# The last residual add of an encoder layer: two engines or one, and the order of the loads

**Trace summary.** The page is one execution under the profiler, slowest core; times in us unless marked ns, Lnnn a source line. Parts: engine busy times, 40 slices in busy tenths (PEclk is TensorE's granted clock), DMA queues, the critical chain, the costliest instruction groups (busy, mean ns, idle before and its releaser), DMA issues.

```text
span 2554.2 us, 31372 instructions
## 1 busy us (share of the span) xinstructions
PE 2346.0 (92%) x11118; PEld 1855.7 (73%) x11118; DVE 1552.0 (61%) x1750; ACT 1223.7 (48%) x1398; POOL 299.2 (12%) x174
## 2 busy tenths in 40 slices
PE   8999999899999999999997599999999999999990
PEld 8888688567889998887886476666666666666660
DVE  4232576554336543226344588888888888888865
ACT  5111333453333432225232376776666766777651
POOL 0000000000000000000000112222222222223212
PEclk9999999999999999999998799999999999999995
DMA  5333133103325553332224499999999999999975
GB/s 195 94 95 99 42 99 99 50 26 143 113 91 156 174 182 123 99 99 87 75 82 165 146 392 399 411 403 403 397 397 397 411 402 396 395 410 404 402 301 219
DMA packets 136989, 579.26 MB, mean 227 GB/s; under 512 B 18088, under 2 KB 20320, under 8 KB 82400
## 3 DMA queue, kind: packets, MB, share of 16 engines
q1 hardware_dynamic: 131808, 561.67, 58.8%
q0 software_dynamic: 5120, 16.79, 2.1%
HBM read 570.01 MB, written 25.17 MB: 233 GB/s over the span
## 4 chain that ended last, share of the span: by engine, by line
PE 59%; DMA 19%; DVE 12%; issue 5%; ACT 4%; POOL 0%; DVEq 0%; SPq 0%; ACTq 0%; POOLq 0%
PE psd L725 36%; DMA e_raw<-in_w_gate_dram 10%; DMA e_raw<-in_w_down_dram 8%; DVE e_lo L2050 5%; PE psx L1114 3%; PE psx L1115 2%; ACT e_hi L1519 2%; PE psd L1142 2%; DVE y_sb L2173 1%; PE psd L1017 1%; PE psd L1018 1%; PE psd L1019 1%; PE psx L1033 1%; PE psx L1032 1%; PE psx L1034 1%
## 5 line engine op out<-in xcount | busy, mean ns | idle before, releaser
L2050 DVE TENSOR_TENSOR e_lo<-e_raw,e_hi 128x2048 fp32r<-128x2048 f32 x320 | 721.0, 2285 | 138.9 <-ACT e_hi L1519 137.5
L1519 ACT ACTIVATE e_hi<-e_raw 128x2048 fp32r<-128x2048 f32 x320 | 602.1, 1912 | 88.5 <-DMA e_raw<-in_w_gate_dram 65.9
L1629 DVE TENSOR_TENSOR w_lo<-w_raw,w_hi 128x1024 fp32r<-128x1024 f32 (+1 forms) x240 | 291.0, 1213 | 554.0 <-ACT w_hi L1192 553.8
L1192 ACT ACTIVATE w_hi<-w_raw 128x1024 fp32r<-128x1024 f32 (+1 forms) x240 | 252.0, 1050 | 681.2 <-PE psd L725 643.2
L1114 PE MATMUL psx<-e_hi,xt_pair 128*128 128x512 f32 x1024 | 430.5, 420 | 67.9 <-DVE e_lo L2050 62.3
L1115 PE MATMUL psx<-e_lo,xt_pair 128*128 128x512 f32 x1024 | 418.3, 408 | 0.0
L1114 PEld LDWEIGHTS psx<-e_hi,xt_pair 128*128 128x128 f32 x1024 | 204.3, 200 | 139.9 <-DVE e_lo L2050 91.8
L660 POOL DMA_INDIRECT y_rows<-y_sb,put_idx x32 | 208.0, 6500 | 592.9 <-DVE y_sb L2173 592.9
L1142 PE MATMUL psd<-e_raw,he 128*128 128x512 f32 x512 | 233.4, 599 | 3.4 <-DVE y_sb L2173 3.4
L1115 PEld LDWEIGHTS psx<-e_lo,xt_pair 128*128 128x128 f32 x1024 | 204.3, 199 | 41.8
L725 PE MATMUL psd<-act_hi,w_hi 128*128 128x512 f32 x576 | 224.2, 389 | 0.0
(11 more groups left out here) (327 smaller groups left out, 3259.6 us busy)
## 6 DMA issues: line engine op xcount, KB each, us to landing
e_raw<-in_w_gate_dram SPq DMA_DIRECT2D x128, 1024.0 KB, 11.2
e_raw<-in_w_up_dram SPq DMA_DIRECT2D x128, 1024.0 KB, 7.8
e_raw<-in_w_down_dram SPq DMA_DIRECT2D x128, 1024.0 KB, 10.1
w_raw<-in_w_in_dram SPq DMA_DIRECT2D x72, 512.0 KB, 3.6
w_raw<-in_w_ckv_dram SPq DMA_DIRECT2D x64, 512.0 KB, 3.7
w_raw<-in_w_out_dram SPq DMA_DIRECT2D x32, 512.0 KB, 3.6
w_raw<-in_w_cq_dram SPq DMA_DIRECT2D x32, 512.0 KB, 3.6
w_raw<-in_w_co_dram SPq DMA_DIRECT2D x32, 512.0 KB, 3.7
```

The lines of the kernel that those rows point to most:

```text
L1192: act.activation(w_hi[j % 2][:, :, 0:w], w_raw[j % 4][:, :, 0:w], ACT.Copy).then_inc(hi_done, 1)
L1519: act.activation(e_hi[n][:, :], raw_at(b, r)[:, :], ACT.Copy).then_inc(e_hi_done, 1)
L1629: dve.tensor_tensor(w_lo[j % 2][:, :, 0:w], w_raw[j % 4][:, :, 0:w], w_hi[j % 2][:, :, 0:w].bitcast(F32), ALU.subtract).then_inc(lo_done, 1)
L2050: dve.tensor_tensor(e_lo[n][:, :], raw_at(b, r)[:, :], e_hi[n][:, :].bitcast(F32), ALU.subtract).then_inc(e_lo_done, 1)
```

**Old kernel.**

- time, median of 3 runs: 2559.45 us (2553.6 to 2560.83)
- profiled execution: its time, its span: 2556.15 us, 2554.2 us
- busy from 2501 to 2554: DVE, GpSimd, ScalarE, TensorE: 32.08, 15.18, 9.77, 0.00 us

**Reference program.**

```python
def rmsnorm(x, g):
    xf = x.astype(jnp.float32)
    y = xf * lax.rsqrt(jnp.mean(xf * xf, axis=-1, keepdims=True) + EPS)
    return (y * g.astype(jnp.float32)).astype(x.dtype)
...
    y_rows = y_rows.reshape(n_rows, D) * row_w[:, None].astype(y_rows.dtype)
    y = jax.ops.segment_sum(y_rows, row_tok, num_segments=N + 1)[:N]   # two expert rows per token
...
    x = x + hier_moe(...)
    return rmsnorm(x, final_norm_g)
```

**Change tried.** DVE adds both expert rows of every tile to the residual, one after the other, and GpSimd adds none. Tile 0's two rows come in two transfers with a semaphore each. The norm's weight is loaded behind tile 1's rows instead of ahead of tile 0's, and DVE waits for it in `finish` instead of ahead of the loop.

```diff
--- before.py
+++ after.py
@@ -315,7 +315,7 @@
         take_copied, put_copied, experts_done = (sem(s) for s in (
             "take_copied", "put_copied", "experts_done"))
         back_land = [sem(f"back_land{t}") for t in range(TT)]
-        f_pair, f_add, f_sq, f_out = (sem(s) for s in ("f_pair", "f_add", "f_sq", "f_out"))
+        back_land_1, f_add, f_sq, f_out = (sem(s) for s in ("back_land_1", "f_add", "f_sq", "f_out"))
         h_store = [sem(f"h_store{r}") for r in range(2)]
         f_store = [sem(f"f_store{r}") for r in range(2)]
 
@@ -570,10 +570,13 @@
                         for r in range(8, 12):
                             down_piece(b + NE, r, e, more=True)
             sp.wait_ge(experts_done, 1)
+            y_of = y_rows.rearrange("(k t p) d -> t p k d", k=2, p=P)
+            sp.dma_start(y_back[0][:, 0, :], y_of[0][:, 0, :]).then_inc(back_land[0], 16)
+            sp.dma_start(y_back[0][:, 1, :], y_of[0][:, 1, :]).then_inc(back_land_1, 16)
+            sp.dma_start(y_back[1][:, :, :], y_of[1]).then_inc(back_land[1], 16)
             sp.dma_start(fin_gain[:, :], final_norm_g.rearrange("(a d) -> a d", a=1).to_broadcast([P, D])).then_inc(gain_land, 16)
-            for t in range(TT):
-                sp.dma_start(y_back[t][:, :, :],
-                             y_rows.rearrange("(k t p) d -> t p k d", k=2, p=P)[t]).then_inc(back_land[t], 16)
+            for t in (2, 3):
+                sp.dma_start(y_back[t][:, :, :], y_of[t]).then_inc(back_land[t], 16)
             for t in range(TT):
                 sp.wait_ge(f_out, t + 1)
                 sp.dma_start(out[0, t * P:(t + 1) * P, :], fin_o[t % 2][:, :]).then_inc(f_store[t % 2], 16)
@@ -683,9 +686,6 @@
             pool.wait_ge(y_store, n_more * 16 + 16 * NE)
             pool.sem_inc(experts_done, 1)
 
-            for t in range(1, TT):
-                pool.wait_ge(back_land[t], 16)
-                pool.tensor_tensor(y_back[t][:, 0, :], y_back[t][:, 0, :], y_back[t][:, 1, :], ALU.add).then_inc(f_pair, 1)
 
         @block.tensor
         def _(pe):
@@ -2217,10 +2217,9 @@
                             e_split(b + NE, r, True)
                         y_add(b + NE)
 
-            dve.wait_ge(gain_land, 16 * 5)
-
             def finish(t):
                 dve.wait_ge(f_sq, t + 1)
+                dve.wait_ge(gain_land, 16 * 5)
                 rstd(t, 1, 1.0 / D)
                 if t >= 2:
                     dve.wait_ge(f_store[t % 2], 16 * (t // 2))
@@ -2228,12 +2227,11 @@
                                          ALU.mult, ALU.mult).then_inc(f_out, 1)
 
             for t in range(TT):
+                dve.wait_ge(back_land[t], 16)
+                link(dve.tensor_tensor(x_res[:, t, :], x_res[:, t, :], y_back[t][:, 0, :], ALU.add))
                 if t == 0:
-                    dve.wait_ge(back_land[t], 16)
-                    link(dve.tensor_tensor(y_back[t][:, 0, :], y_back[t][:, 0, :], y_back[t][:, 1, :], ALU.add))
-                else:
-                    dve.wait_ge(f_pair, t)
-                dve.tensor_tensor(x_res[:, t, :], x_res[:, t, :], y_back[t][:, 0, :], ALU.add).then_inc(f_add, 1)
+                    dve.wait_ge(back_land_1, 16)
+                dve.tensor_tensor(x_res[:, t, :], x_res[:, t, :], y_back[t][:, 1, :], ALU.add).then_inc(f_add, 1)
                 if t:
                     finish(t - 1)
             finish(TT - 1)
```

**After the run.** About level: a run takes 0.33% less time than it did.

The changed kernel takes 2550.79 us (median of 8 runs), beside 2560.11 us for the kernel before in 8 runs. The ratio is 0.9967, 95% interval [0.9956, 0.9977]. By this ratio the change takes off 8.4 us, by the interval 5.9 to 11.3; the two medians lie 9.3 us apart. The forecast was 2551.4 us, 8.0 less than the 2559.45 us known then.

A forecast was written before the change was run, and what follows sets the result against it. The prediction took the last 53 of 2554 us to be shared by DVE, GpSimd and transfers, TensorE having nothing left. Its terms, -4.55 -7.95 -2.5 +7.0 = -8.0 us, gave 2551.4 us, range 2546.5 to 2555.5.

The forecast's parts named there:

- Two DVE products of 128x1 were held by GpSimd: Tail, while GpSimd adds tiles 2 and 3: DVE instructions of 3.86 and 4.43 us shrink to 0.17 each, -7.95 us.
- The hand-over: Tile 1 in the tail: GpSimd's add of its landed rows and passing the sum to DVE go away, -4.55 us.
- Three more adds on DVE's path: Tail, tiles 1 to 3: DVE gets one more add each, about 2.33 us with its link, all on the path, +7.0 us.
- The earlier landing: Tail loads: with the 1 MB gain behind tile 1, that tile lands about 2.5 us earlier, at 2513.5.
- way to no gain: Tail: the two long DVE instructions stay long, about 2559.4 us, or 2562 if tile 1 lands no earlier; no separate chance.

**Why the prediction was right.**

The forecast was 8.0 us less than before, 2551.4 us; by the ratio 8.4 us less (5.9 to 11.3), and a median of 2550.79 us, were measured. The tail, from SyncE's first issue of the last loads to the end of DVE's last scaling, shrank from 48.50 to 40.82 us in the profiled executions. The main cause of the gain is that DVE no longer waits for GpSimd's adds: it had waited 4.62 us for the sum of tile 1 and 7.95 us in two tiny instructions of the norm's reciprocal root, and the three adds that it makes instead cost 7.0 us. With DVE's adds moved but the loads in their old order, the time already fell by 5.9 us (0.9977 [0.9957, 0.9996]) and the tail by 5.2 of 7.68 us. With the changed kernel's GpSimd adding again into tiles that nobody reads, the tail grew by 11.9 us, and the kernel took 1.0020 [1.0010, 1.0031] of the time of before.

- **Two DVE products of 128x1 were held by GpSimd: right.** The forecast saw them end with GpSimd's stretch of two adds (the second does, the first ends inside it), read that as a wait, and expected 3.86 and 4.43 us to shrink to 0.17 each, 7.95 us. They take 0.16 us. That GpSimd was the cause was only a reading then. The changed kernel with GpSimd adding again, into unread tiles, shows it: three DVE instructions that read two tensors took 6.47, 3.85 and 4.42 us in place of 2.29, 0.16 and 0.16. The Trainium skill, "SBUF — State Buffer", section "Who interferes with whom", says that a DVE instruction with two SBUF inputs contends with a GpSimd instruction that reads SBUF; by that rule, the trace agrees, down to 128x1: with one tensor and a per-partition scalar the same products took 0.21 us under a GpSimd add.
- **The hand-over: right.** The forecast took out 4.55 us between tile 1's landing and DVE's add of it; between 2515.93 and 2520.55 us it was 4.62. Now DVE starts 0.02 us after the tile lands. This price is read from the two traces; no run takes out the hand-over alone.
- **Three more adds on DVE's path: right.** The forecast charged 2.33 us for each. In the trace the second add of tile 1 starts 2.33 us after the first (2513.72 to 2516.05), that of tile 2 2.32 (2521.92 to 2524.24), and DVE waits for no tile after tile 1. GpSimd took 4.50 us for such an add and DVE 2.29. The Trainium skill, "GPSIMD Engine Reference", section "Engine selection", puts GpSimd at about half of VectorE's speed on two-input work; the trace agrees with a ratio of 1.97.
- **The earlier landing: right in kind, a little large.** The forecast was 2.5 us for tile 1, half of the 4.95 us between two tiles of 2 MB. Measured from the first issue it is 2.1 us (14.62 to 12.52). Over all six profiled executions, an engine takes up tile 1 12.31 to 12.52 us after the first issue with the new order and 14.51 to 14.74 with the old, about 2.3 apart. What is missing in the changed kernel's trace lies mostly at the start: the forecast took 4.7 us for a first transfer of 1 MB from the gain's, and the rows took about 5.0 (issued at 2501.20, first read by DVE at 2506.26). With the old order of loads under the new adds tile 1 came 2.2 us later and the tail was 2.47 us longer. Alone, with GpSimd still adding, the new order shortened the traced tail by 1.75 us and the time by nothing measurable (1.0001 [0.9990, 1.0011], which leaves room for as much).
- **The sum.** -4.62 (hand-over) -7.95 (two products) -2.10 (landing) +7.0 (three adds) is -7.67 us; the traced tail lost 7.68. The prediction's way to no gain, that the two products were slow for a reason of their own, fell: as soon as GpSimd stopped adding, they took 0.16 us.

What is left open is small. The runs give 8.4 us and the traced tails 7.68; the interval (5.9 to 11.3) holds both. In the two profiled executions the tail starts 0.11 us apart (2501.31 and 2501.20), and what follows it takes 4.4 us in both, so these show no gain outside it. That forecast and time agree to less than 1 us is in part luck: the interval is 5.4 us wide, and the terms come from one trace each.

**What to carry to other kernels.**

A helper engine that shares a tail with DVE is priced by what DVE waits while it works, not by the work it takes over: here three GpSimd adds of 4.50 us saved DVE three adds of 2.33 us and cost its path 12.6 us (4.62 of hand-over and 7.95 of held instructions). Look in the trace for tiny DVE instructions that take microseconds and end where a GpSimd instruction ends; then see whether they read two tensors, and whether DVE could do the helper's work itself. Giving only the tiny ones another form moves the wait: with the root's products on one tensor operand the kernel took 1.0002 of its time [0.9993, 1.0012], because the next two-tensor instruction waited in their place.

**What the runs showed of the hardware that was not expected.**

The exclusion goes both ways and takes turns. In the changed kernel with GpSimd adding again, the add that started 0.05 us behind a DVE add took 6.59 us, and one that was not held 4.48. The Trainium skill, "SBUF — State Buffer", section "SBUF: two separate sides", calls the shared pair of ports an exclusive lock that the earlier instruction holds to its end; by that rule, the trace agrees, as 6.59 is 4.48 plus nearly all of the DVE add's 2.29. At such distances the recorded starts do not tell which engine goes first: with the new order of loads alone, GpSimd still adding, DVE's scaling is recorded 0.03 us ahead of a GpSimd add, and yet the add took its 4.50 us and the scaling 6.67 us in place of 2.35.

When DVE issued one two-tensor instruction right behind another while GpSimd waited, GpSimd went in between. With the root's products on one operand, the scaling ended at 2528.87 and DVE's next add, recorded from 2528.80, took 6.58 us, 4.29 over its 2.29, close to one whole GpSimd add of 4.50. So in this tail a DVE stream without a gap did not keep GpSimd out.
